# Two norm chunks taken into the head of an eight-core diffusion step, and the order of four folds

## The edit

The first two norm chunks are transposed ahead of the twelfth group of sums, made full and rounded in the head, and the first one gets its low part there. ScalarE's scaling of tile 6 moves ahead of its copy of the twelfth group. The PSUM banks of the first eight chunks and the places of the full chunks are reordered. The first product waits for three full chunks. The four folds of the last kernel spectrum follow chunks 7, 9, 11 and 13 instead of 8, 9, 10 and 11. Two semaphores go.

```diff
-LAST_KERNEL_AFTER = 8
+LAST_KERNEL_AFTER = (7, 9, 11, 13)
-FIRST_BANKS = (0, 3, 6, 7, 1, 2, 4, 5)
+FIRST_BANKS = (3, 2, 0, 6, 7, 1, 4, 5)
+EARLY = 2
...
+def first_places(mem, stage):
+
+    flat_stage = stage[:].rearrange("p s t -> p (s t)")
+    return [mem["gates"][:, 512 * i:512 * i + 512] for i in range(2)] + [flat_stage[:, 512 * i:512 * i + 512] for i in range(4)]
...
-    full = [flat_stage[:, 512 * i:512 * i + 512] for i in range(4)] + [mem["gates"][:, 512 * i:512 * i + 512] for i in range(2)]
+    full = first_places(mem, stage)
...
+        def wait_full(eng, count):
+
+            eng.wait_ge(full_done, count - EARLY)
...
-            for n in range(CHUNKS):
+            for n in range(1, CHUNKS):
                 if lo_splitter(n) == "pool":
                     split_chunk_lo(nc.gpsimd, n)
...
-                pe.wait_ge(full_done, n - 5 if n < KD + 2 else n - 1)
+                wait_full(pe, n - 4 if n < KD + 2 else n - 1)
...
                         if n == 0:
                             wait_lo(pe, KD * i + k)
-                        elif (i, k) == (0, 0):
-                            pe.wait_ge(full_done, 2)
+                            if (i, k) == (0, 0):
+                                wait_full(pe, 3)
...
-            for n in range(CHUNKS):
+            for n in range(EARLY, CHUNKS):
                 g, k = n // KD, n % KD
-                act.wait_ge(full_done, n + 1)
+                wait_full(act, n + 1)
                 nc.scalar.activation(columns(h_hi[:, k, :], g), chunk(n), ACT.Copy).then_inc(hi_done, 1)
...
-            for n in range(CHUNKS):
+            for n in range(EARLY, CHUNKS):
...
-                if LAST_KERNEL_AFTER <= n < LAST_KERNEL_AFTER + 4:
-                    if n == LAST_KERNEL_AFTER:
+                if n in LAST_KERNEL_AFTER:
+                    if n == LAST_KERNEL_AFTER[0]:
                         dve.wait_ge(spec_out[1], 16)
-                    butterflies(step, tt, *last_kernel, only=[n - LAST_KERNEL_AFTER])
-                    if n == LAST_KERNEL_AFTER + 3:
+                    butterflies(step, tt, *last_kernel, only=[LAST_KERNEL_AFTER.index(n)])
+                    if n == LAST_KERNEL_AFTER[-1]:
                         dve.sem_inc(kernel_folded, 1)
...
+            def turn_chunks(chunks, count):
+
+                pe.wait_ge(read, count)
+                for k in chunks:
+                    for t in GROUPS[0]:
+                        last = nc.tensor.transpose(first_turned(ps, k)[:, t * P:(t + 1) * P], norm.x[:, t, k * P:(k + 1) * P], mem["ident"][:])
+                return last
+
             for g in range(3, 12):
                 if g == 4:
                     pe.wait_ge(prompt_read, 1)
+                if g == 11:
+                    pe.wait_ge(norm.scaled, 1)
+                    turn_chunks((0, 1), 9).then_inc(turned, 1)
                 spectrum(g)
-            pe.wait_ge(norm.scaled, 1)
-            for count, chunks in ((9, (1, 5)), (10, (0, 4)), (11, (2, 3)), (12, (6, 7))):
-                pe.wait_ge(read, count)
-                for k in chunks:
-                    for t in GROUPS[0]:
-                        nc.tensor.transpose(first_turned(ps, k)[:, t * P:(t + 1) * P], norm.x[:, t, k * P:(k + 1) * P], mem["ident"][:])
+            turn_chunks((2, 5), 10)
+            turn_chunks((3, 4), 11)
+            turn_chunks((6, 7), 12)
...
+                if g == 11:
+                    norm.scale(act, 2, range(6, 7))
                 act.wait_ge(full, sums_at(g))
...
-            norm.scale(act, 2, range(6, 7))
+            for k in range(EARLY):
+                act.wait_ge(chunks_full, k + 1)
+                nc.scalar.activation(h_all_hi[:, k, 0:3 * P], first_full[k][:, 0:3 * P], ACT.Copy).then_inc(chunks_hi, 1)
...
                 if g in (5, 8, 11):
                     norm.invert(dve, g // 3 - 1)
+                if g == 11:
+                    dve.wait_ge(turned, 2)
+                    dve.wait_ge(prompt_out, 16)
+                    for k in range(EARLY):
+                        nc.vector.tensor_scalar(first_full[k][:, 0:3 * P], first_turned(ps, k), mem["gain_mix"][:, k, 0:1], mod[:, k, 0:1],
+                                                ALU.mult, ALU.add).then_inc(chunks_full, 1)
                 dve.wait_ge(odd, g + 1)
...
+            dve.wait_ge(chunks_hi, 1)
+            tt(h_all_lo[:, 0, 0:3 * P], first_full[0][:, 0:3 * P], h_all_hi[:, 0, 0:3 * P].bitcast(F32), ALU.subtract)
```

More of the change, by code:

```diff
@@ L490, in project_and_hyena @@
     ada_rows = first_memory["ada_rows"]
-    flat_stage = stage[:].rearrange("p s t -> p (s t)")
-    full = [flat_stage[:, 512 * i:512 * i + 512] for i in range(4)] + [mem["gates"][:, 512 * i:512 * i + 512] for i in range(2)]
+    full = first_places(mem, stage)
     with Phase(nc, "proj") as ph:
@@ L664, in wait_lo @@
         def wait_lo(eng, n):
-            eng.wait_ge(lo_by[lo_splitter(n)], sum(lo_splitter(i) == lo_splitter(n) for i in range(n + 1)))
+            if n:
+                eng.wait_ge(lo_by[lo_splitter(n)], sum(lo_splitter(i) == lo_splitter(n) for i in range(1, n + 1)))
+        def wait_full(eng, count):
+            eng.wait_ge(full_done, count - EARLY)
         def columns(a, g):
@@ L677, in split_chunk_lo @@
             g, k = n // KD, n % KD
-            eng.wait_ge(hi_done, n + 1)
+            if n >= EARLY:
+                eng.wait_ge(hi_done, n + 1 - EARLY)
             eng.tensor_tensor(columns(h_lo[:, k, :], g), chunk(n), columns(h_hi[:, k, :], g).bitcast(F32), ALU.subtract)\
@@ L924, in _ @@
             nc.gpsimd.memset(ada_rows, 0.0).then_inc(places_clear, 1)
-            pool.wait_ge(hi_done, CHUNKS)
+            pool.wait_ge(hi_done, CHUNKS - EARLY)
             wait_lo(pool, CHUNKS - 2)
@@ L988, in later_modulation @@
                     if p == 0:
-                        pe.wait_ge(full_done, CHUNKS)
+                        wait_full(pe, CHUNKS)
                     for side in range(SIDES):
@@ L1269, in _ @@
                 if n == KD - 1:
-                    dve.wait_ge(full_done, KD)
+                    wait_full(dve, KD)
                     for i in range(2):
@@ L1564, in filter_and_spectra @@
         vec2_in = ph.sem("other_vectors_in")
-        warm = ph.sem("table_warmed")
         mlp_in = ph.sem("mlp_inputs_in")
@@ L1593, in filter_and_spectra @@
         edge = ph.sem("edge_done")
-        first_kept = ph.sem("first_rows_kept")
         bias_in = ph.sem("filter_bias_in")
@@ L1605, in filter_and_spectra @@
         sums_copied = ph.sem("sums_copied")
-        norm_turned = ph.sem("norm_transposed")
+        turned = ph.sem("norm_or_first_chunks_transposed")
         norm_read = ph.sem("norm_read")
@@ L1615, in filter_and_spectra @@
         pool_step = ph.sem("pool_step")
+        chunks_full, chunks_hi = (ph.sem(f"first_chunks_{what}") for what in ("full", "hi"))
+        first_full, (h_all_hi, h_all_lo) = first_places(mem, stage), mem["h_split"]
         norm.semaphores(ph)
@@ L1887, in _ @@
                 last = nc.tensor.transpose(ps[:, SIZE_BANK, c * P:(c + 1) * P], part_rows[:, 0, c * P:(c + 1) * P], mem["ident"][:])
-            last.then_inc(norm_turned, 1)
+            last.then_inc(turned, 1)
             pe.wait_ge(k_lo_done, NT)
@@ L1914, in _ @@
                 act.dma_start(rows[r:r + n, 1, :], src).then_inc(rows1_in, 16)
-            nc.scalar.activation(buffers["warm_out"][:], mem["ones"][:, 0:8], ACT.Silu).then_inc(warm, 1)
+            nc.scalar.activation(buffers["warm_out"][:], mem["ones"][:, 0:8], ACT.Silu)
             def copy_group(g):
@@ L1931, in _ @@
             act.wait_ge(shifts_done, 2)
-            act.wait_ge(warm, 1)
             for i in range(2):
@@ L2084, in _ @@
                     nc.vector.tensor_copy(second, first).then_inc(edge, 1)
-                    nc.vector.tensor_copy(kept[:, j // 8, :], first).then_inc(first_kept, 1)
+                    step.do(nc.vector.tensor_copy(kept[:, j // 8, :], first))
                     dve.wait_ge(edge, 2 * (j // 8) + 2)
@@ L2101, in add_bias @@
                     dve.wait_ge(biased_hi, 1)
-                dve.wait_ge(first_kept, i + 1)
                 tt(kept[:, i, :], kept[:, i, :], bias_rows[0:1, :], ALU.add).then_inc(bias_added, 1)
@@ L2118, in filter_norm @@
             def filter_norm():
-                dve.wait_ge(norm_turned, 1)
+                dve.wait_ge(turned, 1)
                 sums = ps[:, SIZE_BANK, :].rearrange("p (c q) -> p c q", q=P)
@@ L2973, in build @@
                 h_hi, h_lo = (b[:].rearrange("p (k t) -> p k t", k=KD) for b in (big_hi, big_lo))
+                mem["h_split"] = h_hi, h_lo
                 filter_memory = dict(filter_buffers(nc))
```

## The computation

```python
h = _rmsnorm(x, p['norm_mix_w']) * (1 + scale_m) + shift_m
proj = h @ p['w_in']                 # u_hy = proj[..., :1536]
k = _hyena_kernel(L, *p['hy_filt'])  # filter over 2 L positions
y = jnp.fft.irfft(jnp.fft.rfft(v, n=n, axis=1) * jnp.fft.rfft(k, n=n, axis=0)[None], n=n, axis=1)[:, :L]
```

## Baseline

| | before |
|---|---|
| time, median of 2 runs | 680.31 us |
| the profiled execution's own time | 679.17 us |
| its span on the slowest core | 677.1 us |
| TensorE busy | 633.6 us (94%) |
| VectorE busy | 392.5 us (58%) |
| ScalarE busy | 206.3 us (30%) |
| GpSimd busy | 156.4 us (23%) |
| busy in 110 to 115 us: TensorE, VectorE | 3.10, 4.95 us of 5 |
| busy in 115 to 120 us: TensorE, VectorE | 4.92, 4.93 us of 5 |
| busy in 120 to 125 us: TensorE, VectorE | 2.08, 4.74 us of 5 |

### Its profile

How to read it: one execution, slowest core, us unless ns; L and a number is a source line. 1 busy time by engine, 2 the same in 40 slices (tenths; PEclk the granted TensorE clock), 3 DMA queues, 4 the chain that set the end, 5 groups by cost and what they waited for, 6 DMA issues and landing times. The chain is left out here.

```text
span 677.1 us, 10106 instructions; the slowest of 8 cores (663.6 to 677.1 us)
## 1 busy us (share of the span) xinstructions
PE 633.6 (94%) x4071; PEld 567.0 (84%) x4071; DVE 392.5 (58%) x881; ACT 206.3 (30%) x335; POOL 156.4 (23%) x140
## 2 busy tenths in 40 slices
PE   4699998799999999999999799999999999999995
PEld 1244897676778989999998799999897999999995
DVE  2377747932112343398898732945855888888212
ACT  3355697411212322233222441210123322222001
POOL 2333298632020211240000323455000001101000
PEclk9997997899999999999999958999999999999999
DMA  5999161559780105443526888993325767676740
GB/s 154 321 346 315 53 218 63 187 187 348 244 288 1 62 1 180 151 154 132 146 38 224 270 244 275 337 280 114 124 97 192 225 208 224 209 217 202 245 146 35
DMA packets 74278, 126.25 MB, mean 186 GB/s; under 512 B 5133, under 2 KB 62197, under 8 KB 68599
## 3 DMA queue, kind: packets, MB, share of 16 engines
q1 hardware_dynamic: 73795, 125.56, 57.6%
q10 hardware_dynamic: 436, 0.04, 0.1%
HBM read 110.30 MB, written 15.29 MB: 185 GB/s over the span
## 5 line engine op out<-in xcount | busy, mean ns | idle before, releaser
L2504 PE MATMUL psum<-strip_squares,strip_weights 128*128 128x180 f32 (+1 forms) x896 | 144.5, 324 | 0.9 <-DVE strip_squares L2888 0.8
L2504 PEld LDWEIGHTS psum<-strip_squares,strip_weights 128*128 128x128 f32 x896 | 142.3, 192 | 2.9 <-issue 1.6
L260 PE MATMUL psum<-head_big_hi,w_hi 128*128 128x256 f32 (+3 forms) x386 | 103.3, 335 | 3.3 <-POOL head_big_lo L679 3.3
L2905 DVE SCALAR_TENSOR_TENSOR strip_conv_acc<-psum,par,strip_conv_acc 128x120 f32<-128x120 f32 (+1 forms) x352 | 92.3, 340 | 17.7 <-ACT strip_conv_acc L2734 17.7
L262 PE MATMUL psum<-head_big_lo,w_hi 128*128 128x256 f32 (+3 forms) x386 | 100.0, 326 | 0.0
L264 PE MATMUL psum<-head_big_hi,w_lo 128*128 128x256 f32 (+3 forms) x386 | 99.8, 326 | 0.0
L260 PEld LDWEIGHTS psum<-head_big_hi,w_hi 128*128 128x128 f32 x386 | 67.1, 191 | 16.3 <-issue 12.8
L262 PEld LDWEIGHTS psum<-head_big_lo,w_hi 128*128 128x128 f32 x386 | 66.9, 190 | 4.2
L264 PEld LDWEIGHTS psum<-head_big_hi,w_lo 128*128 128x128 f32 x386 | 66.8, 190 | 4.3
L915 POOL TENSOR_TENSOR w_lo<-w_raw,w_hi 128x2048 fp32r<-128x2048 f32 (+1 forms) x6 | 28.1, 4678 | 103.5 <-ACT w_hi L1121 103.5
L2734 ACT ACTIVATE strip_conv_acc<-psum,par 128x144 f32<-128x144 f32 x44 | 20.8, 472 | 81.8 <-PE psum L2504 81.7
(11 more groups left out here) (338 smaller groups left out, 1037.9 us busy)
## 6 DMA issues: line engine op xcount, KB each, us to landing
strip_weights<-ffn_w_up SPq DMA_DIRECT2D x22, 1024.0 KB, 6.2
later_ada<-ada_w SPq DMA_DIRECT2D x16, 1024.0 KB, 8.2
filt_ada<-ada_w SPq DMA_DIRECT2D x8, 1024.0 KB, 13.7
w_raw<-w_in SPq DMA_DIRECT2D x8, 1024.0 KB, 6.8
strip_weights<-ffn_w_down SPq DMA_DIRECT2D x8, 1024.0 KB, 6.1
strip_weights<-w_in SPq DMA_DIRECT2D x6, 1024.0 KB, 11.7
rownorm_x<-x_sample SPq DMA_DIRECT2D x8, 512.0 KB, 6.8
scratch_kt<-kt_spec SPq DMA_DIRECT2D x4, 1024.0 KB, 3.9
```

The source lines that it names most:

```text
L260: ins = nc.tensor.matmul(out, wh, x_hi(k, i), start=begin, stop=False)
L2504: ins = nc.tensor.matmul(out, weight_block(u, k, j), x_of(k), start=first and k == 0, stop=last and k == n - 1)
L2905: ins = stt(out=out, in0=strip_grid(up_bank(n))[:, r0 + dy:r1 + dy, 1 + dx:1 + dx + OWN_W], scalar=tap_weight(i, loc, t), in1=out, op0=ALU ...
```

## Measured

New time over old: 1.006, so slower.

| | before | after |
|---|---|---|
| median time | 679.89 us (26 runs) | 685.62 us (28 runs) |
| ratio to before, 95% interval | | 1.006 (1.0041 to 1.0079) |
| the profiled execution's own time | 679.17 us | 686.45 us |
| its span on the slowest core | 677.1 us (core 7) | 684.4 us (core 5) |
| TensorE busy | 633.6 us (94%) | 631.8 us (92%) |

The kernel became 0.6% slower.

A forecast was written before the change was run, and what follows sets the result against it. The prediction took VectorE to set the pace where the change acts, with TensorE waiting for its chunks. An earlier start of 0.2 to 0.4 us and about 0.8 us from the folds made about 1.1 us: 679.2 us, range 677.0 to 681.4.

The forecast's parts named there:

- The head: End of head: scaling, copy, subtraction and last six transposes form a new chain ending at 110.0 us, against TensorE's 108.56 us.
- The early chunks bring 0.2 to 0.4 us: Behind the stage boundary: VectorE has two chunks less (1.24 us), TensorE starts near 111.5 instead of 111.90 us; 0.2 to 0.4 us.
- Folds one chunk apart leave the work equal and hide better, 0.8 us back: Four folds on VectorE: spread, each hides behind TensorE's steps; about 0.8 us of TensorE's 2.47 us wait comes back.
- What is won reaches the end: After the last chunk: TensorE is busy without a break, so what is won at the folds should reach the end.
- The strongest way to slower: Folds and head: spread folds only move the wait, VectorE being busy throughout; the head's 1.4 us later end stays, 681.7 us.

## Looking back

### Why the prediction was wrong

The forecast was 679.2 us, a gain of 1.1 us, and the kernel took 685.62 us, 1.006 of the time before (1.0041 to 1.0079). The main cause of the outcome is the new order of the four folds on VectorE: put alone into the kernel before, it gave 685.13 us (1.0058 of before). It leads on some cores to a meeting of two engines. GpSimd splits the second weight unit in one operation of 4.5 us (the weight split). VectorE's low part of norm chunk 17 (what is left of the chunk behind rounding), which takes 0.41 us when nothing holds it, starts just behind this operation and takes 4.67 us; TensorE waits 3.8 us for the next full chunk, and its clock stands at 0.50 for the following 3 us. In the profiled execution two of eight cores had it. With the weight split moved behind the last chunk of GpSimd and all else of the change kept, the kernel took 680.38 us (0.9997 of before).

- **The head.** The forecast was that a new chain, which starts with ScalarE's last scaling, ends TensorE's head near 110.0 us, and that the first product starts near 111.5 us instead of 111.90 us. Measured on core 5: 110.37 and 111.61 us, where the head ran 0.22 us later from VectorE's addition for the tenth group of sums on. This step held. (The reciprocal that the scaling waits for follows the eleventh of the twelve groups, not the tenth; no number hangs on it.)
- **The early chunks bring 0.2 to 0.4 us.** The first product did start 0.3 to 0.6 us earlier on every core, counted from that addition, but nothing of it was left later. Up to the first matmul of the third token group the five quickest cores took 40.0 to 40.1 us before, and 39.9 to 40.1 us with the early chunks alone and the folds in their old order. That kernel took 679.75 us, 0.9998 of before (0.998 to 1.0016), and TensorE's wait for the folds stayed at 2.51 us (2.47 us before).
- **Folds one chunk apart leave the work equal and hide better, 0.8 us back.** This is the step that failed. The work was not equal: the four folds took 5.0 us instead of 3.9 us, since three of them, at 1.06 to 1.79 us, stood beside a low part on GpSimd and were stretched; before, this held for one, at 1.75 us. They hid no better: one wait of 2.47 us became two of 2.00 and 1.91 us on core 5. With the fold order alone, the four quickest cores took 40.5 to 40.6 us up to the third token group: 0.5 us lost where 0.8 us were to come back, even where nothing was held. And the new order let the meeting happen. Behind the second wait, which stands behind the fold after chunk 13, core 5 was granted 0.80 and 0.64 of the clock in 127 to 133 us. So chunk 19 came late, VectorE waited 0.66 us for it, and the 0.92 us by which its low part of chunk 17 had led the weight split were gone, together with 0.30 us that GpSimd saved on chunk 18. What takes the clock on some cores is open: core 0 had the same wait of 1.91 us and kept 1.00.
- **What is won reaches the end.** The step behind that, that TensorE is busy without a break once the last chunk is there, held; but it passed a loss on. From the third token group to the end the two held cores took 529.3 and 532.8 us, the others 523.7 to 533.4 us, so nothing was made up.
- **The strongest way to slower** named spread folds that only move the wait, with a head that ends 1.4 us later, 681.7 us. Its word on the folds was right: they moved the wait. Its price came from the head, which cost nothing, as the early chunks alone show; that the time went to this side is in so far luck. The long GpSimd operation 0.92 us behind VectorE was in neither sum.

That the meeting costs this much shows the other way round as well: with the weight split two chunks earlier in the kernel before, so that it meets chunk 17, seven cores waited 4.1 us and the kernel took 685.24 us (1.0065 of before).

The Trainium skill, "SBUF — State Buffer", section "Who interferes with whom", says that a VectorE instruction with two inputs in SBUF contends with a GpSimd instruction that reads SBUF, that the port pair which the two share is an exclusive lock, and that issue order decides who blocks. The trace agrees: 4.67 us instead of 0.41 us behind a 4.52 us operation, and on core 1, where VectorE got in first, 0.42 us for VectorE and 4.90 us for GpSimd. VectorE's full chunks, which read PSUM, were not held by the same GpSimd operation (six instructions, three chunks, in 2.22 us on core 1).

One other difference is not the main cause: core 5 waited 4.8 us for the load of the strip spectrum far behind, and did not before. Such a wait, 4.9 us, also stood on core 4 of the kernel with the weight split moved late, which was no slower than before. The slowest core of the profiled execution had a span 7.3 us longer than before (684.4 against 677.1 us): from the first product to the third token group it took 5.9 us more, behind that 1.7 us more, and ahead of it 0.3 us less. What makes that load late on a core is not shown.

### What to carry to other kernels

Before moving small operations on VectorE, list the long two-input operations of GpSimd in the same stretch and by how much they miss VectorE's; a margin under a microsecond, here 0.92 us, is a hidden condition of the schedule, and here a wait of 0.66 us for one late chunk used up most of it. Put such a long operation where only work that nobody waits for soon can be held by it: here four chunks later, with no cost in the time (0.9997 of before). Where eight cores run the same program and the slowest counts, look at each core: six of eight were not held, and the slowest was one of the two others.

### What was not expected of the hardware

The same program took two courses on cores of one execution. On cores 0, 3, 4 and 6 of the kernel after TensorE kept the full clock from 112 to 136 us, on cores 1, 2, 5 and 7 the granted clock was 0.73 to 0.82; what parts them is not shown. Yet the full clock brought only about 1.3 us from the first product to the third token group (33.1 to 33.2 against 34.4 and 34.6 us on the unheld cores): on the four cores with full clock TensorE waited 6.8 us in all for full chunks, on the two others 4.1 and 3.5 us. The loss does not come every time either: four of the 28 executions took less than 680 us, and no trace shows one of these.

The order of two starts decided sharply. Recorded 0.08 us behind GpSimd, VectorE was held for 4.72 us (the kernel before with the weight split earlier, core 5); recorded 0.02 us behind it, VectorE still got in first (the kernel after, core 1).
